# Block products of a triangular inverse in 32x32 tiles, paired z units and scan bases, and an earlier sum of squares, in a hybrid encoder block on eight cores

**Profile.** The page is one execution under the profiler, slowest core; times in us unless marked ns, Lnnn a source line. Parts: engine busy times, 40 slices in busy tenths (PEclk is TensorE's granted clock), DMA queues, the critical chain, the costliest instruction groups (busy, mean ns, idle before and its releaser), DMA issues.

```text
span 345.5 us, 6651 instructions; the slowest of 8 cores (340.0 to 345.5 us)
## 1 busy us (share of the span) xinstructions
PE 301.4 (87%) x2902; PEld 194.2 (56%) x2902; DVE 127.0 (37%) x271; ACT 109.0 (32%) x233; POOL 20.7 (6%) x26
## 2 busy tenths in 40 slices
PE   0659999959999989999999899988899999867744
PEld 0659899859999755754756566643353333222233
DVE  1792559597755442413255323121101010000123
ACT  5740469905433322371412112350112120000132
POOL 0670003000000100000220000000000000000000
PEclk9995999985999999999999999998999999989995
DMA  7998030030030199976433698986999999999700
GB/s 193 298 335 307 6 124 1 2 121 2 2 123 4 48 308 327 357 275 233 167 122 121 207 377 289 362 289 237 324 313 340 347 340 350 345 351 327 311 0 30
DMA packets 13196, 74.45 MB, mean 215 GB/s; under 512 B 1264, under 2 KB 3952, under 8 KB 4720
## 3 DMA queue, kind: packets, MB, share of 16 engines
q1 hardware_dynamic: 13168, 74.03, 62.2%
HBM read 73.77 MB, written 0.26 MB: 214 GB/s over the span
## 4 chain that ended last, share of the span: by engine, by line
PE 68%; DMA 11%; DVE 10%; ACT 6%; issue 2%; SPq 0%; DVEq 0%; ACTq 0%
PE dense L973 28%; PE extra L758 10%; DMA ring_b<-stream 9%; PE dense L690 4%; PE dense L692 3%; PE dense L691 3%; DMA xn<-x_in 3%; DVE n_lo L1287 2%; PE extra L864 2%; PE extra L831 2%; PE dense L1013 2%; PE extra L874 2%; PE dense L989 2%; PE extra L805 1%; PE extra L703 1%
## 5 line engine op out<-in xcount | busy, mean ns | idle before, releaser
L690 PE MATMUL dense<-n_hi,kv_hi 128*128 128x264 f32 x128 | 43.9, 343 | 15.1 <-DVE kv_lo L524 12.0
L692 PE MATMUL dense<-n_hi,kv_lo 128*128 128x264 f32 x128 | 39.6, 309 | 0.0
L691 PE MATMUL dense<-n_lo,kv_hi 128*128 128x264 f32 x128 | 39.6, 309 | 0.0
L690 PEld LDWEIGHTS dense<-n_hi,kv_hi 128*128 128x128 f32 x128 | 27.3, 213 | 17.4 <-DVE kv_lo L524 12.4
L691 PEld LDWEIGHTS dense<-n_lo,kv_hi 128*128 128x128 f32 x128 | 27.5, 215 | 0.3 <-issue 0.2
L973 PE MATMUL dense<-ring_b,k_t 128*64 128x512 f32 x88 | 26.5, 597 | 1.2 <-issue 1.0
L692 PEld LDWEIGHTS dense<-n_hi,kv_lo 128*128 128x128 f32 x128 | 27.4, 214 | 0.0
L1188 ACT ACTIVATE conv_t<-dense 128x512 f32<-128x512 f32 x12 | 7.2, 598 | 62.8 <-PE dense L973 58.9
L973 PE MATMUL dense<-ring_b,n_own 128*64 128x512 f32 x72 | 25.1, 610 | 0.0
L973 PE MATMUL dense<-ring_a,k_t 128*64 128x512 f32 x80 | 21.4, 595 | 2.0 <-issue 2.0
L973 PE MATMUL dense<-ring_a,n_own 128*64 128x512 f32 x72 | 20.4, 611 | 0.0
(11 more groups left out here) (299 smaller groups left out, 501.9 us busy)
## 6 DMA issues: line engine op xcount, KB each, us to landing
ring_b<-stream SPq DMA_DIRECT2D x29, 1024.0 KB, 13.5
ring_a<-stream SPq DMA_DIRECT2D x28, 1024.0 KB, 13.7
ring_c<-stream SPq DMA_DIRECT2D x6, 1024.0 KB, 9.6
a_wide<-stream SPq DMA_DIRECT2D x3, 1024.0 KB, 16.8
xn<-x_in SPq DMA_DIRECT2D x4, 528.0 KB, 9.3
ring_a<-stream SPq DMA_DIRECT2D x2, 512.0 KB, 9.4
masks<-masks_in SPq DMA_DIRECT2D x1, 800.0 KB, 12.9
h_t<-x_own SPq DMA_DIRECT2D x1, 256.0 KB, 12.0
```

The costliest lines, as they stand in the source:

```text
L690: mm(o, kv_hi[:, i % 2, w], n_hi[:, k, t], start=first_k, stop=False)
L691: mm(o, kv_hi[:, i % 2, w], n_lo[:, k, t], start=False, stop=False)
L692: last = mm(o, kv_lo[:, i % 2, w], n_hi[:, k, t], start=False, stop=last_k)
```

**Starting point.**

- time of the profiled execution: 347.36 us
- its span on the slowest core (core 1): 345.5 us
- spans of the eight cores: 340.0 to 345.5 us
- granted TensorE clock, core 1 (1.0 is full speed): 0.946
- median clock of cores 0 to 3, of cores 4 to 7: 0.961, 0.916
- PE (TensorE) busy: 301.4 us, 87%
- DVE (VectorE), ACT (ScalarE) busy: 127.0, 109.0 us
- HBM read: 73.77 MB
- a dense unit of two matmuls, at 183.17 us in the chain of waits: 1.01 us
- a z unit of one matmul, at 163.65 us in the same chain: 1.00 us

**Reference program.**

```python
n = rms_norm(h, g_mix)
proj = n @ w_in                      # b, c, x, q, k, v, z, beta, alpha, gate_a, gate_dn
y_a = c_a * dwconv_centred(b_a * x_a, conv_a)
q, k, v = silu(dwconv_centred(qkv))  # q, k also l2-normed, 4 heads of 128
# gated_delta_rule, in chunks of 64 tokens, once in each direction:
a = where(strict, (k * beta) @ k.T * decay, 0)        # 64 x 64 for each chunk and head
t_inv = inverse(eye + a)                              # triangular
u, w = t_inv @ (v * beta), t_inv @ (k * beta * exp(g))
v_new = u - w @ state
state = state * exp(g_last) + (k * exp(g_last - g)).T @ v_new
o = (q * exp(g)) @ state + (q @ k.T * decay) @ v_new
y_dn = rms_norm(o, g_dn_norm) * silu(z)
h = h + (sigmoid(gate_a) * (y_a @ w_a_out) + sigmoid(gate_dn) * (y_dn @ w_dn_out)) @ w_o
h = h + square(relu(rms_norm(h) @ w_ff1)) @ w_ff2
h = h + sigmoid(rms_norm(h) @ w_ple_gate) * (p @ w_ple_proj)
out = rms_norm(h, g_final)
```

**Modification.** In "join" the second product (gap factor times transposed inverse) was made with 64x64 tiles from a copy of the gap factor that VectorE had spread over two half-masked column halves, g_wide. Now it is made in 32x32 tiles straight from the compact g_c, as "cross2" does, by a shared helper, and the widened copy with its semaphore is gone. A z unit is now two matmuls, one for each output half, and there are four units in place of eight. "base" n and n + 1 are made together ahead of an odd step, the matmuls of the two alternating between row halves and banks; the unit of filling behind base 1 goes with it. The row sums of squares of the last dense job (pg) are put behind its fifth unit of eight in place of behind the last.

Two hunks are left out here: the one that drops the g_wide tile views and the one that drops its semaphores.

```diff
 
+    if len(JOBS[j]) == 1:
+        return [(PANEL_AT[JOBS[j][0]], k + i) for i in range(2)]
     return [(PANEL_AT[w], k) for w in JOBS[j]]
...
     if j + 1 == len(JOBS) or JOBS[j + 1][0] != "halo":
-        return [("unit", j, k) for k in range(n)]
+        return [("unit", j, k) for k in range(0, n, 2 if len(JOBS[j]) == 1 else 1)]
     steps = []
...
     for step in (("maps", 0), ("maps", OWN_MAPS), ("maps", 1), ("own_qk",), ("rows",), ("maps", 2), ("own_q",),
-                 ("maps", 3), ("links", 1), ("links", 2), ("links", 3), ("base", 0), ("base", 1)):
+                 ("maps", 3), ("links", 1), ("links", 2), ("links", 3), ("base", 0)):
         s.append(step)
         fill(MAPS_FILL)
     for n in range(1, CH - 1):
+        if n % 2:
+            s.append(("base", n))
         s.append(("step", n))
-        if n < CH - 2:
-            s.append(("base", n + 1))
         fill(SCAN_FILL)
...
     s += rest
-    s += [*job_units(pg), ("row_norm", 1), ("evac", pg), ("turn", pg), ("finish", pg)]
+    s += [*job_units(pg)[:5], ("row_norm", 1), *job_units(pg)[5:], ("evac", pg), ("turn", pg), ("finish", pg)]
     return s + [("final",)]
...
 
+            def blocks(g, at, lhs, rhs, turn=0):
+
+                for i in range(g * GS, (g + 1) * GS):
+                    for t in range(4) if i < NB * H else (2, 3):
+                        last = mm(compact_bank(at)[quarter(t ^ turn), i - g * GS, :], lhs[quarter(t), i, :],
+                                  rhs[quarter(t), i, :], start=True, stop=True)
+                return last
+
             def sets_of(m, g):
...
                 chunks(g, g, sets_of(tri_x, g), sets_of(g_c, g)).then_inc(join_s[g], 1)
-                pe.wait_ge(gwide_s[g], l)
                 if g == 1:
                     pe.wait_ge(xt_s[0], l)
                 elif l > 1:
                     pe.wait_ge(xt_s[1], l - 1)
-                chunks(g, 2, lambda rows, i: g_wide[g][rows, i, :], sets_of(xt_c, g)).then_inc(join_s[g], 1)
+                blocks(g, 2, g_c, xt_c).then_inc(join_s[g], 1)
 
...
                 pe.wait_ge(xt_s[g], GROW - 1)
-                for i in range(g * GS, (g + 1) * GS):
-                    for t in range(4) if i < NB * H else (2, 3):
-                        last = mm(compact_bank(g)[quarter(t ^ 1), i - g * GS, :], g_c[quarter(t), i, :],
-                                  xt_c[quarter(t), i, :], start=True, stop=True)
-                last.then_inc(gap_s[g], 1)
+                blocks(g, g, g_c, xt_c, turn=1).then_inc(gap_s[g], 1)
 
...
 
-                b, e = scan_chunk(n)
                 if n == 0:
                     pe.wait_ge(smap_s, NB - 1)
-                elif n >= 2:
-                    pe.wait_ge(sta_s, n - 1)
-                    pe.wait_ge(std_s, n - 1)
+                else:
+                    pe.wait_ge(sta_s, n)
+                    pe.wait_ge(std_s, n)
                 for h in range(H):
-                    last = mm(step_bank(n, h), k_tok[half(e), b, h, :], v_tok[half(e), b, h, :], start=h % 2 == 0,
-                              stop=n == 0 and h % 2 == 1)
+                    for i in range(2 if n else 1):
+                        b, e = scan_chunk(n + i)
+                        last = mm(step_bank(n + i, h), k_tok[half(e), b, h, :], v_tok[half(e), b, h, :], start=h % 2 == 0,
+                                  stop=n == 0 and h % 2 == 1)
                 if n == 0:
...
                 src = sources[what]
-                x = src[:, k, 1:1 + C] if src is n_own else src[:, k, :]
-                alone = len(JOBS[j]) == 1
-                for n, at in enumerate(unit_matmuls(j, k)):
-                    e, first_k, last_k = (k % 2, k < 2, k >= nk - 2) if alone else (n, k == 0, k == nk - 1)
-                    last = mm(dense[half(e), j % 2, :], x, weights(*at), start=first_k, stop=last_k)
-                    if (("unit", j, k), n) in ENDS_AT:
+                last_unit = k == nk - (2 if len(JOBS[j]) == 1 else 1)
+                for e, at in enumerate(unit_matmuls(j, k)):
+                    x = src[:, at[1], 1:1 + C] if src is n_own else src[:, at[1], :]
+                    last = mm(dense[half(e), j % 2, :], x, weights(*at), start=k == 0, stop=last_unit)
+                    if (("unit", j, k), e) in ENDS_AT:
                         last.then_inc(used_s, 1)
-                if k == nk - 1:
+                if last_unit:
                     last.then_inc(job_s, 1)
...
                     .then_inc(gev_s[g] if l else x_s[g], 1)
-                if l:
-                    dve.wait_ge(gev_s[g], l)
-                    for h in range(2):
-                        last = V.tensor_scalar(g_wide[g][:, :, quarter(h)], of_group(g_c, g), in_half[h], None, ALU.mult)
-                    last.then_inc(gwide_s[g], 1)
 
...
```

More of the change, by code:

```diff
@@ L407, in encoder_block @@
         n_wide = [by_set(lin[:, 0:A_N]) for lin in (yx_lin, a_lin)]
-        g_wide = [lin[:, A_N:A_N + GS * C].rearrange("p (i n) -> p i n", i=GS) for lin in (a_lin, yx_lin)]
         tri_x = by_set(z_lin[:, 0:A_N])
@@ L458, in encoder_block @@
         by_group = lambda name: [sem(f"{name}{g}") for g in range(GROUPS)]
-        kk_s, gap_s, gev_s, gwide_s, join_s, x_s, xt_s = (by_group(n) for n in (
-            "kk_done", "gap_done", "gap_copied", "gap_widened", "x_joined", "x_made", "xt_made"))
+        kk_s, gap_s, gev_s, join_s, x_s, xt_s = (by_group(n) for n in (
+            "kk_done", "gap_done", "gap_copied", "x_joined", "x_made", "xt_made"))
         ident32_s, seed_s, n_s, krun_s = (sem(n) for n in (
```

**Forecast.** TensorE was taken as the bound from the joins to the scan, the weight stream from 290 to 320 us. Terms summed to 13 us; some 8 in full and half the rest left 12, giving 339.5 us, range 333 to 346.

**Effect.** Run time went up by 1.2%.

The changed kernel took 351.75 us (median of 20 runs, 348.79 to 368.23), the kernel before 351.56 us beside it. The ratio of the changed kernel to the kernel before is 1.0116 (95% interval 1.0078 to 1.0155): slower by 1.2%, where faster by 3.5% was forecast. The ratio leaves out executions in which one die ran behind the other at a lower clock, so it does not follow from the two medians. The profiled execution took 353.18 us, with a span of 351.4 us on the slowest core (core 0), 345.5 us before.

A forecast was written before the change was run, and what follows sets the result against it.

The forecast's parts named there:

- the sizes of the pieces: Joins, z, bases: a 32x32 product about 0.81 us for 1.22; z pairs save 4.0 us, base pairs 3.2 us.
- The wait for v_tok: Between the joins: dropping the widened copy takes VectorE work away, which may close one wait of 1 us.
- The idle time in front of the turn of pg: At the end: of 2.58 us idle, all but some 0.8 us can hide behind three moved units, saving 1.8 us.
- the sum: Whole kernel: products 3.3, a wait 1, z units 4.0, bases 3.2 and the end 1.8 us, together 13 us.
- What the change saves there it saves on the path.: Joins to scan: TensorE is the bound, busy almost without a gap, so savings there count on the path.
- the clock: Joins to scan: TensorE was taken to run at full clock.
- The way to a slower result that the prediction named: Joins and scan: denser TensorE work lowers the clock, stream stays the bound, ending at 354 us; slower by over 2%: 0.02.
- the weight stream: From 290 to 320 us it is the bound (share 0.99); middle gains count only as far as loads start earlier.
- The halving: Some 8 us up to 184 to 193 us counted in full, half of what comes after, leaving 12 us.
- the 4.0 us of the z units: Middle: a one-matmul z unit takes as long as one of two, so four fewer units give 4.0 us.
- the 1.8 us of the last job: At the end: idle time between pg's row sums and its turn hidden behind three moved units, saving 1.8 us.

**Why the prediction was wrong.**

**Main cause.** The change made TensorE's work shorter by about what was forecast, and opened three kinds of gaps in its stream of work, with stretches at half clock behind most of them; together these cost more than the work saved. With the joins' tiles and the z pairs both put back, the kernel took 343.18 us, a ratio of 0.984 to the kernel before; with both in, 1.012. That is 2.7% between them, all of it in two parts that had been forecast to save 8 us. With the z pairs alone put back the ratio was 0.9996, with the tiles alone 0.998, so the pairs cost 1.2 to 1.4% and the tiles 1.3 to 1.5%.

**Right: the sizes of the pieces.** The second product of a join in 32x32 tiles takes 0.82 us (1.22 before), two z matmuls side by side 1.01 us (1.00 for one before), two bases 1.09 us (1.09 for one before). The wait for v_tok shrank from 1.25 to 0.3 us, as foreseen. The idle time in front of the turn of pg fell from 2.58 to 0.78 us. The bases and the sums, alone in the kernel, gave 1.6%, about 5.5 us (3.8 to 7.2 by the interval) for the 5.0 that the sum had for them.

**Wrong: "What the change saves there it saves on the path."** From the joins to the scan TensorE was taken for the bound, so every microsecond less of its work was counted in full; from the first grow to the scan 4.3 us less were forecast, and the cores took 9.0 us more in the mean. The step was read from a profile in which TensorE was busy without gaps at full clock. That tells that each wait was then covered, not by how much. Three covers ran out:

- Instructions. Shorter instructions are used up sooner, and the 32x32 form needs two for one. While the first six weight loads (1 MB each) fill the DMA engines, the next 16 KB of TensorE's instructions come 11.0 us after the last on core 6. The kernel before uses 424 instructions in the 13.6 us between its two packets there, the changed one 508 in the 11.0 us, and then it stands still for 1.6 to 3.5 us on every core, and for 0.75 to 1.7 us more between 136 and 148 us on seven of them. All these stops are whole blocks of 256 instructions apart and end 2.3 to 3.1 us after such a packet starts. With these loads held back and no instruction of TensorE changed, the packet came after 8.5 us and the first stall vanished on all eight cores, but later ones of up to 2.5 us came, at other block ends, and the kernel took 351.7 us all the same. With the 64x64 tiles back, all of them vanished.
- Input of the next job. Four z units in place of eight bring the wa job four units forward, to before GpSimd has made its input, which had 8.4 us to spare before: 2.1 us idle on every core. The sum had counted the units that go and had not asked what they stood in front of.
- Filling behind the scan. One dense unit is left there in place of four, and ScalarE's queue (the norm, a table load, a sigmoid) holds back the bank that is to be emptied: idle 2.45 us in place of 0.70.

With the four pairs kept and only two units of filling put elsewhere (and the 64x64 tiles back), both of the last two gaps closed, and the ratio went from 0.998 to 0.974. So it is the gaps and not the pairs.

**Wrong: the clock.** It was taken at 1.00 through the middle. Behind the gaps it was granted at 0.50 (1.2 GHz), for 17.9 us from 110 to 245 us in the mean over the cores, 1.7 us before. A unit in such a stretch took 1.91 us in place of 1.01. At half speed 16 us more cost some 8 us; the gaps themselves add 3.8 + 2.1 + 1.75 = 7.7 us. That is nearly 16 us against a saving of 13: an estimate of 3 us lost, and the mean span rose by 3.4 us (343.3 to 346.7). The Trainium skill, "TensorE: Matmul & The Clock Gate", section "HAM oscillation — how this bites in real kernels", describes a kernel whose TensorE pauses for data again and again, 3 to 5 us at a time, and starts each burst at the lower clock. The traces agree on the lower clock behind a pause, but show it behind shorter ones too (0.9 to 3.5 us in the changed kernel), and not behind each: the 2.1 us in front of wa had no such stretch on three cores of eight. The way to a slower result that the prediction named was a lower clock too, but from denser work. The traces speak against that: with the paired z units and the paired bases in place and the gaps closed, the clock stayed at 1.00 but for 2.6 us; and with the 32x32 joins in, the z units put back and the weight loads capped at two in flight, the two cores without a stall in the join were at 0.50 for 3.4 and 0.0 us only.

**Partly right: the weight stream.** It was to swallow half of what is gained late. With the gaps away, what was left of the change came through: 1.6% for a sum of 5.0 us, and 1.0% (3.6 us) for the z pairs with a sum of 4.0 us. The halving was too cautious, and it was not what failed. Its sum was off too: 8.3 us in full and half of the other 5.0 make 10.8 and not 12; 12 comes out if the 1.8 us of the last job count in full. And the 4.0 us of the z units do not belong to the stretch up to 193 us, as the four units are missing behind the scan.

**What stays open.** Which property of the DMA load delays the instruction packets. Capping the loads at two in flight brought the kernel with z put back from 0.9996 to 0.987, but left the stall in the join on six of eight cores and others behind it on all eight, and the DMA engines nearly as busy. Nor was the clock changed by itself: that the half-clock stretches follow from the gaps is not shown by a run of its own and rests on their coming and going together in eight kernels.

**What to carry to other kernels.**

When an engine is busy without gaps, each piece of work in its stream also covers a wait, and a piece made shorter or taken out uncovers it. Before summing savings, list what the next steps need (the input of another engine, a bank, the next instructions) and how long it takes, and move the filling with the saving: here two units in other places were worth 2.4%. Price a new gap of TensorE at its own length and the half-clock stretch behind it.

**What the runs showed of the hardware that was not expected.**

- TensorE's instructions come by DMA in 16 KB packets, 256 recorded instructions each, through the engines that carry the weights. In the quiet stretch of the joins, 87 to 113 us on one core, they start 3.6 to 7.2 us apart and nothing waits; under six loads of 1 MB the next one came after 11.0 us (8.5 with the loads held back), and TensorE stopped after 508 more instructions. All 72 stops for instructions in four kernels end 2.2 to 3.3 us after a packet starts.
- "issue" in the waits and in the chain can be this (3.50 us inside the second product of a join), or a wait for another engine (2.10 us in front of wa, where GpSimd's last step on ya ends 0.1 us before). The place tells which here: the stops for instructions are multiples of 256 recorded instructions apart (3,259, 3,771, 4,027, 4,539), the wait for ya is behind 4,777. A stop inside a product whose inputs were all there points to instructions as well.
- The same gap is followed by stretches of different length at clock 0.50 on different cores: 3.4 us on core 6 and 10.2 us on core 3 behind the same stall of 2.67 us, and none on core 2, where the stall was 1.58 us. The six cores without the stretch at 0.81 span 340.8 to 348.5 us after, the four without it before 340.0 to 345.5. How much of the wider spread is due to the half clock was not tried; the slowest core sets the time.
